# Projections in pieces of two matmuls, and ScalarE's reads of them two steps behind

## The edit

A projection of eight matmuls into one bank was two pieces of four; it is now four pieces of two, for every tile. All pieces, about twice as many entries of q, z and out, are spread over the same steps. ScalarE reads a step's results after the exp two steps on, where the step is at or behind the first step of tile 5's sel call and none of the steps s to s + 3 has index turns; elsewhere one step on as before, and never ahead of an earlier read.

```diff
+LATE_READS_FROM = 5
+LAST = 3
 def front_pieces(j):
-    return [("xT", j, 0, 1), ("qi", j, 0, 1)], [(k, j, w, half) for k in "qz" for w in range(2) for half in range(2)]
+    return [("xT", j, 0, LAST), ("qi", j, 0, LAST)], [(k, j, w, part) for k in "qz" for w in range(2) for part in range(LAST + 1)]
...
         if i_ >= MIX_APART:
-            b_.insert(4, ("mxT", i_ - 1, 0, 1))
+            b_.insert(2 * (LAST + 1), ("mxT", i_ - 1, 0, LAST))
...
-        second_ += [("out", i_ - 1, h, half) for h in range(2) for half in range(2)]
+        second_ += [("out", i_ - 1, h, part) for h in range(2) for part in range(LAST + 1)]
...
+READS = {}
+for s_ in sorted(FILL):
+    later_ = s_ >= FIRST["sel", LATE_READS_FROM] and not any(s_ + d in RELUS for d in (0, 1, 2, 3)) and s_ + 2 < len(STEPS)
+    at_ = s_ + 2 if later_ else s_ + 1
+    at_ = max([at_] + list(READS))
+    READS.setdefault(at_, []).extend(FILL[s_])
...
-            def project_job(key, half, lhs, rhs, c0, n, parts):
+            def project_job(key, part, lhs, rhs, c0, n, parts):
...
-                k0, k1 = (0, 8) if parts == 1 else (4 * half, 4 * half + 4)
+                k0, k1 = (0, 8) if parts == 1 else (2 * part, 2 * part + 2)
...
-            def silu_job(j, w, half):
+            def silu_job(j, w, part):
...
-                for kc in range(4 * half, 4 * half + 4):
+                for kc in range(2 * part, 2 * part + 2):
...
-                read_out_pieces(FILL.get(s - 1, ()))
+                read_out_pieces(READS.get(s, ()))
...
-            read_out_pieces(FILL.get(len(STEPS) - 1, ()))
+            read_out_pieces(READS.get(len(STEPS), ()))
```

More of the change, by code:

```diff
@@ L107 @@
 OPENING += [("hid", 1, 0, 0), ("kct", 0, 0, 0)] + FRONT[1][0] + [("hid", 1, 1, 0), ("cmpo", 1, 0, 0)]
-OPENING += [("qT", 0, w, 1) for w in range(2)] + QUERIES[1] + [("qiT", 1, 0, 1)]
+OPENING += [("qT", 0, w, LAST) for w in range(2)] + QUERIES[1] + [("qiT", 1, 0, LAST)]
 PROLOGUE = [p for p in OPENING if p[0] not in ("bias", "hid", "key", "cmpo", "kcs", "kct")]
 for w_ in range(2):
-    for half_ in range(2):
-        put(w_, "z", 1, w_, half_)
-EPILOGUE = [("mxT", NQ - 1, 0, 1)] + [("out", NQ - 1, h, half) for h in range(2) for half in range(2)]
+    for part_ in range(LAST + 1):
+        put(w_, "z", 1, w_, part_)
+EPILOGUE = [("mxT", NQ - 1, 0, LAST)] + [("out", NQ - 1, h, part) for h in range(2) for part in range(LAST + 1)]
 RELUS = {}
@@ L127 @@
     if i_ >= SELECT_LATE_FROM:
-        put(min(at_ + 9, s0 - 3), "nsT", i_, 0, 1)
+        put(min(at_ + 9, s0 - 3), "nsT", i_, 0, LAST)
     else:
-        put(d0 - 1 if i_ == 0 else d0 + max(0, min(7, n_ - 3)), "nsT", i_, 0, 1)
+        put(d0 - 1 if i_ == 0 else d0 + max(0, min(7, n_ - 3)), "nsT", i_, 0, LAST)
     at_ = min(max(at_ + 1, d0 + 1), last_)
@@ L134 @@
     if nxt_:
-        first_ += [("qT", i_ + 1, w, 1) for w in range(2)]
+        first_ += [("qT", i_ + 1, w, LAST) for w in range(2)]
     if i_ + 2 < NQ:
@@ L138 @@
         if i_ >= MIX_APART:
-            b_.insert(4, ("mxT", i_ - 1, 0, 1))
+            b_.insert(2 * (LAST + 1), ("mxT", i_ - 1, 0, LAST))
         elif i_ >= 1:
-            a_.insert(0, ("mxT", i_ - 1, 0, 1))
-        second_ += a_ + b_ + [("qiT", i_ + 2, 0, 1)]
+            a_.insert(0, ("mxT", i_ - 1, 0, LAST))
+        second_ += a_ + b_ + [("qiT", i_ + 2, 0, LAST)]
     elif i_ >= 1:
-        second_.append(("mxT", i_ - 1, 0, 1))
+        second_.append(("mxT", i_ - 1, 0, LAST))
     if i_ >= 1:
-        second_ += [("out", i_ - 1, h, half) for h in range(2) for half in range(2)]
+        second_ += [("out", i_ - 1, h, part) for h in range(2) for part in range(LAST + 1)]
     mid_ = min(last_, at_ + 2)
@@ L166, with job_of @@
 BEFORE = {}
-def job_of(kind, j, w, half):
+def job_of(kind, j, w, part):
     return (kind, j, 0) if kind == "z" else (kind, j, w)
@@ L180, in number_jobs @@
     begun = None
-    for kind, j, w, half in order:
-        key = job_of(kind, j, w, half)
+    for kind, j, w, part in order:
+        key = job_of(kind, j, w, part)
         if key not in BEFORE:
@@ L194, in number_jobs @@
                 in_bank[bank] = key
-        if half == 1 and (kind != "z" or w == 1):
+        if part == LAST and (kind != "z" or w == 1):
             JOB[key] = len(JOB)
@@ L763, in transpose_job @@
                 m.then_inc(p_F, 1)
-            def project_job(key, half, lhs, rhs, c0, n, parts):
+            def project_job(key, part, lhs, rhs, c0, n, parts):
                 bank = BANK[key]
-                if half == 0 or parts == 1:
+                if part == 0 or parts == 1:
                     bank_free(key)
-                k0, k1 = (0, 8) if parts == 1 else (4 * half, 4 * half + 4)
+                k0, k1 = (0, 8) if parts == 1 else (2 * part, 2 * part + 2)
                 for kc in range(k0, k1):
@@ L774, in project_job @@
                     m.then_inc(p_F, 1)
-            def silu_job(j, w, half):
-                if (w, half) == (0, 0):
+            def silu_job(j, w, part):
+                if (w, part) == (0, 0):
                     bank_free(("z", j, 0))
-                for kc in range(4 * half, 4 * half + 4):
+                for kc in range(2 * part, 2 * part + 2):
                     m = mm(FF[:, w, :], hT_b[:, kc, :], wQb[:, kc, 1024 * w + 512:1024 * w + 1024], kc == 0, kc == 7)
-                if (w, half) == (1, 1):
+                if (w, part) == (1, LAST):
                     m.then_inc(p_F, 1)
@@ L795, in index_products, with piece @@
                 m.then_inc(p_sc, 1)
-            def piece(kind, j, w, half):
+            def piece(kind, j, w, part):
                 if kind == "xT":
@@ L804, in piece @@
                 elif kind == "q":
-                    project_job((kind, j, w), half, hT_b, wQb, 1024 * w, 512, 2)
+                    project_job((kind, j, w), part, hT_b, wQb, 1024 * w, 512, LAST + 1)
                 elif kind == "z":
-                    silu_job(j, w, half)
+                    silu_job(j, w, part)
                 elif kind == "qiT":
@@ L823, in piece @@
                     e.wait_ge(a_F, READ["mxT", j, 0])
-                    project_job((kind, j, w), half, mixT, wOb, 512 * w, 512, 2)
+                    project_job((kind, j, w), part, mixT, wOb, 512 * w, 512, LAST + 1)
             def qk(s):
@@ L886, in pv @@
                 m.then_inc(p_pv, 1)
-            for kind, j, w, half in OPENING:
+            for kind, j, w, part in OPENING:
                 if kind == "bias":
@@ L903, in _ @@
                         e.wait_ge(v_KT, NT)
-                    piece(kind, j, w, half)
+                    piece(kind, j, w, part)
             compressed_done(e)
@@ L1074, in read_out_pieces @@
             def read_out_pieces(pieces):
-                for kind, j, w, half in pieces:
+                for kind, j, w, part in pieces:
                     if kind == "z":
-                        if (w, half) == (1, 1):
+                        if (w, part) == (1, LAST):
                             read_out_job((kind, j, 0))
-                    elif kind != "out" and half == 1:
+                    elif kind != "out" and part == LAST:
                         read_out_job((kind, j, w))
@@ L1107, in _ @@
                 elif kind not in ("bias", "key"):
-                    read_out_pieces([(kind, j, w, half)])
-                    if (kind, j, w, half) == ("q", 0, 1, 1):
+                    read_out_pieces([(kind, j, w, part)])
+                    if (kind, j, w, part) == ("q", 0, 1, LAST):
                         x_front(1)
```

## The program it belongs to

```python
def hybrid_layer(x, ...):
    h = rms_norm(x, norm_gain)
    (q_n, kc, vc, ks, vs, kw, vw, gate_logits, z_n,
     q_d, k_d, v_d, qi, ki, wi, z_d) = split_columns(einsum('bsd,dc->bsc', h, w_in), IN_WIDTHS)
    ...                                                     # RMSNorm and RoPE of queries and keys
    o_cmp, p_cmp = compressed_branch(qn, kc_cmp, vc_cmp)    # "cmp"
    sel_idx = selection_indices(p_cmp)
    o_sel = selected_branch(qn, ks_r, vs, sel_idx)          # "sel": 16 blocks of 64 keys
    o_win = window_branch(qn, kw_r, vw)                     # "win": 512 keys back
    o_nsa = (g0 * o_cmp + g1 * o_sel + g2 * o_win) * silu(z_n)
    o_dsa = dsa_branch(qd, kd, v_d, qi_r, ki_r, wi) * silu(z_d)   # "dsa": top 256 keys by an indexer
    return x + einsum('bsc,cd->bsd', concatenate([o_nsa, o_dsa]), w_out)
```

## Where the time went without the edit

| what | value |
|---|---|
| median of 3 runs | 1561.11 us |
| profiled execution, its own time | 1560.14 us |
| its span, slowest core | 1558.6 us (cores 1548.5 to 1558.6) |
| TensorE busy | 1169.0 us, 75% |
| VectorE busy | 1147.0 us, 74% |
| ScalarE busy | 1119.0 us, 72% |
| GpSimd busy | 729.2 us, 47% |
| chain that ended last | PE 39%, ACT 18%, DVE 16%, issue 13%, POOL 6% |

### Its profile

The page is one execution under the profiler, slowest core; times in us unless marked ns, Lnnn a source line. Parts: engine busy times, 40 slices in busy tenths (PEclk is TensorE's granted clock), DMA queues, the critical chain, the costliest instruction groups (busy, mean ns, idle before and its releaser), DMA issues.

```text
span 1558.6 us, 35414 instructions; the slowest of 8 cores (1548.5 to 1558.6 us)
## 1 busy us (share of the span) xinstructions
PE 1169.0 (75%) x10724; PEld 609.9 (39%) x10724; DVE 1147.0 (74%) x1895; ACT 1119.0 (72%) x1434; POOL 729.2 (47%) x854
## 2 busy tenths in 40 slices
PE   2766676765777777777877787787878878879795
PEld 1444444432333334343434343443434424435353
DVE  2666665277578788887989898897979879789600
ACT  3777773456667778676877778787887877789685
POOL 2567854778786565462727172533515226020201
PEclk9899998878899899797999999998999979989898
DMA  7677655210101100101010101010000000000001
GB/s 223 161 169 174 179 145 150 68 38 5 36 25 46 46 16 18 46 1 46 2 46 2 46 2 46 1 46 1 15 33 2 30 17 2 31 1 2 28 2 41
DMA packets 37620, 77.54 MB, mean 50 GB/s; under 512 B 6848, under 2 KB 16064, under 8 KB 37056
## 3 DMA queue, kind: packets, MB, share of 16 engines
q1 hardware_dynamic: 37440, 75.27, 17.4%
HBM read 66.87 MB, written 8.39 MB: 48 GB/s over the span
## 4 chain that ended last, share of the span: by engine, by line
PE 39%; ACT 18%; DVE 16%; issue 13%; POOL 6%; DMA 5%; ACTq 1%; DVEq 0%; SPq 0%; POOLq 0%
PE p_pp L642 23%; ACT s_ET L928 10%; PE p_ff L642 9%; DVE s_junk L1337 6%; PE p_oo L642 6%; ACT s_RR L928 2%; ACT s_junk L928 2%; DMA s_wst<-wO 2%; DMA s_wst<-w 2%; POOL s_ktmpb L1503 2%; DVE s_kbufa L1142 2%; DMA s_xta<-x_all 1%; POOL s_ktmp2a L1482 1%; PE p_ff L645 1%; DVE s_krota L1142 1%
## 5 line engine op out<-in xcount | busy, mean ns | idle before, releaser
L928 ACT ACTIVATE s_ET<-p_pp 128x1024 bf16<-128x1024 f32 x644 | 641.0, 1026 | 150.1 <-PE p_pp L642 144.0
L1337 DVE TENSOR_SCALAR_CACHE_REDUCE s_junk<-s_SC,s_thr 128x512 uint8<-128x512 f32 (+14 forms) x165 | 429.7, 2604 | 18.0 <-DVE s_thr L1147 0.2
L642 PEld LDWEIGHTS p_oo<-s_Vaug,s_ET 128*128 128x128 bf16 x4960 | 235.0, 100 | 178.5 <-issue 74.3
L642 PE MATMUL p_oo<-s_Vaug,s_ET 128*128 128x65 bf16 x4960 | 265.0, 198 | 15.0 <-ACT s_OwinA L928 6.1
L642 PE MATMUL p_pp<-s_QMT,s_KT 128*128 128x512 bf16 x544 | 168.2, 391 | 68.8 <-ACT s_ET L928 60.9
L642 PE MATMUL p_pp<-s_i,s_negd 128*128 128x512 bf16 x544 | 189.3, 434 | 0.0
L1503 POOL TENSOR_TENSOR s_OselA<-s_OselA,s_cfB 128x512 f32<-128x512 f32 x16 | 16.7, 1044 | 368.3 <-DVE s_SC L1142 211.5
L642 PE MATMUL p_pp<-s_QdT,s_KT 64*128 64x512 bf16 x544 | 120.2, 434 | 70.4 <-ACT s_ET L928 27.0
L642 PE MATMUL p_ff<-s_wQb,s_xhb 128*128 128x512 bf16 (+1 forms) x640 | 150.8, 369 | 18.8 <-ACT s_xhb L928 13.1
L1147 DVE TENSOR_SCALAR s_thr<-s_thr,s_widths 128x1 f32<-128x1 f32 x330 | 80.3, 243 | 36.6 <-DVE s_thr L1147 0.9
L642 PE MATMUL p_pp<-s_KT,s_QiT 64*128 64x512 bf16 (+1 forms) x284 | 58.6, 402 | 51.7 <-ACT s_ET L928 49.3
(11 more groups left out here) (184 smaller groups left out, 2182.7 us busy)
## 6 DMA issues: line engine op xcount, KB each, us to landing
s_xta<-x_all SPq DMA_DIRECT2D x32, 512.0 KB, 5.9
s_wst<-wQ SPq DMA_DIRECT2D x32, 291.5 KB, 5.4
s_wst<-w SPq DMA_DIRECT2D x32, 256.0 KB, 4.1
s_xt<-x_own SPq DMA_DIRECT2D x16, 512.0 KB, 3.7
s_xr<-x_own SPq DMA_DIRECT2D x16, 512.0 KB, 3.6
y<-s_xr SPq DMA_DIRECT2D x16, 512.0 KB, 2.6
s_wst<-wO SPq DMA_DIRECT2D x16, 256.0 KB, 4.2
s_csa<-cs_all SPq DMA_DIRECT2D x32, 64.0 KB, 2.1
```

The source lines that it names most:

```text
L642: return e.matmul(out, lhsT=lhsT, rhs=rhs, start=start, stop=stop, skip_group_check=True)
L928: return e.activation(out=out, in_=in_, func=func, **kw)
L1337: e.tensor_scalar(out=junk8[:, 0:n], in0=SC[:, 0:n], scalar1=thr[:, 0:1], scalar2=None, op0=ALU.is_ge, op1=ALU.add, accum_out=thr[:, 1:2]) ...
```

## A guess before measuring

From tile 5 on, TensorE and ScalarE were taken to race, VectorE close behind. Of about 32 us off TensorE's path, 25 us were counted after VectorE's cap and tiles without gain: 1561 - 25 = 1536 us, range 1515 to 1556.

## Timing with the edit

The edit saved 0.55% of the run time.

The changed kernel takes 1552.49 us (median of 4 runs, 1550.74 to 1553.28) against 1560.94 us before: ratio 0.9945, 95% interval 0.9933 to 0.9957, so 8.5 us faster. A gain of 25 us was forecast.

A forecast was written before the change was run, and what follows sets the result against it.

The forecast's parts named there:

- A read one step later finds its matmuls done, and the exp goes first: At ScalarE's reads from tile 5 on: reading later avoids its 0.94 us wait and TensorE's 1.07 us standstill at the transposes.
- About 32 us come off TensorE's path: Tiles 5 to 13: half to two thirds of some 55 us of standstill (63 reads at 0.9 us) goes.
- estimated 55 us of standstill: TensorE's standstill in tiles 5 to 13: seven jobs a tile outside the index turns, 63 reads at 0.9 us each.
- A piece of two matmuls holds up a step by half as much: ScalarE's read of a projection piece: about 0.5 us for two matmuls instead of 1.02 us for four.
- VectorE caps it ... which leaves about 36 us: VectorE's threshold search must end before the next tile's mask; spare time: 100.9 us of output-projection waits, less the last stretch's.
- the last stretch: The last 98 us, VectorE busy 12.42 us: no gain, and perhaps two output-projection waits near the longest (32.5 us).
- Tiles that already wait for the mask (13.7 us) gain nothing: Tiles where TensorE already waits for VectorE's mask, 13.7 us in all, were to get no faster.
- The rival, waits for banks that are read two steps late: TensorE waits for unread banks at qi, z, qiT: 27 waits of 2 us, 54 us, near 1583 us; slower 0.10.

## Afterwards

### Why the forecast of 1536 us was too low

The change made the kernel 8.5 us faster (ratio 0.9945, 0.9933 to 0.9957), where 25 us were forecast. The main cause: the loop from one tile's mask to the next became the limit as soon as TensorE ran ahead. In this loop the mask lets TensorE begin a tile's dsa call, the index turns at its start go through TensorE and ScalarE, and VectorE makes the index scores of them and searches for the next tile's threshold, which gives the next mask; in one such loop of 98.8 us the search took 62.5 us. With the search cut from eleven passes to nine in both kernels (two left out, so the thresholds are coarser), the same change was worth 47.0 us (1535.99 to 1488.96 us).

- **"A read one step later finds its matmuls done, and the exp goes first": right.** The read of the transposes starts without ScalarE's 0.94 us of waiting, and TensorE's 1.07 us behind it is gone; 0.54 us of waiting for that read came in its place. TensorE's waits for the exp fell from 148.3 to 69.4 us.
- **"About 32 us come off TensorE's path": too small.** With nine search passes, reads two steps behind, without the finer pieces, took off 48.7 us. Of the estimated 55 us of standstill (63 reads at 0.9 us) nearly all could be had, not half to two thirds.
- **"A piece of two matmuls holds up a step by half as much": nearly right, but no gain on top of the late reads.** A piece takes 0.59 us, against 1.02 us for four matmuls. Finer pieces alone, with nine passes, gave 23.4 us; added to the late reads they gave nothing measurable (1488.96 against 1487.34 us), as what they took off the waits for the exp (26.1 us) came back in good part as waits for banks (19.6 us).
- **"VectorE caps it ... which leaves about 36 us": this is the step that failed.** The cap was seen, its size was not: at 36 us it lay above the 32 us, so only 7 us were taken off. VectorE's spare time had been taken as its waits for the output projection in the kernel before, summed from 380 us to the end, less a guess of 65 us for the last stretch. By stretch these waits are 18.9 us from 330 to 600 us (where ScalarE's reads stay one step behind), nothing from 600 to 790 us, 11.6 us from 790 to 1460 us, and 70.3 us behind that. So only 11.6 us of this spare time stood where the late reads act. From the mask of tile 9 to that of tile 15 this core gained 7.2 us with the change: the 11.6 us of waiting went, and 6.2 us came back as longer waits for the relu of the index turns (21.5 to 27.7 us). The chain runs from the mask through those turns; that a TensorE held by the mask comes later to them is my reading, as no run changed the index turns by themselves.
- **"Tiles that already wait for the mask (13.7 us) gain nothing": too small a measure of how far the search already held the kernel.** With nine passes the kernel before was 25.3 us faster. The 13.7 us of waits were gone, and TensorE's busy time fell by 12.6 us (1169.0 to 1156.4 us) at a granted clock of 0.924 and 0.929 for the two dies instead of 0.915 and 0.914; no run takes the two apart.
- **The last stretch gains nothing: nearly right.** 97.6 us lay between the last mask's end and the end of the span on the slowest core before, 94.8 us on the slowest core after (1558.6 - 1461.0, 1551.1 - 1456.3); on the same core it shrank by 0.8 to 3.4 us.
- **The rival, waits for banks that are read two steps late: present, not decisive.** TensorE's waits for a bank whose result ScalarE had not yet read grew from 14.0 to 42.0 us. With nine passes they are as long, and the kernel is still 47.0 us ahead. With nine passes and late reads of pieces of four matmuls they are 22.4 us, and the time is level.

On occupancy: by the Trainium skill ("Perfetto Trace Analysis", section "Identifying the Most-Contended Engine"), occupancy names the engine to work on for VectorE, ScalarE and GpSimd. Here VectorE has the highest of the three, 74% before and after alike, and it holds most of the loop that the kernel met: the trace agrees. Its share of the chain went from 16% to 43% at this same occupancy; how soon it would be met stood in its waits, stretch by stretch.

### What to carry to other kernels

Before pricing a relief on one engine, find the next engine's spare time in the very stretches that are relieved: a sum over the whole span counted 36 us where 11.6 us stood. Ask too whether the next engine's chain runs back through the engine that is relieved, as this loop did: part of the spare time then comes back as waits. When two halves of a change each give the whole gain, a limit elsewhere is the first thing to suspect: shorten that other engine's work in the kernel before and in the one after, and the difference of the two shows what the change is worth without that limit (47.0 us here, against 8.5 us). Read a result so late that its producer has finished, and put the work that others wait for ahead of it: with nine passes that alone was worth 48.7 us.

### What the runs showed of the hardware

TensorE's wait was followed by a lower clock. The changed kernel waits 3.18 us for the mask of tile 14; in the windows view the granted clock was 1.00 up to and through that gap, and then fell (length, busy us of PE, PEld, DVE, ACT and POOL, clock, DMA):

```profile
1346.00:1350.00 4.00, 0.82 (x6) 0.29 (x5) 3.61 (x6) 0.72 (x1) 0.00 (x0) 1.00 0.00 0
1350.00:1353.00 3.00, 2.60 (x29) 1.40 (x28) 2.34 (x8) 2.22 (x3) 0.00 (x0) 0.59 0.46 175
1353.00:1361.00 8.00, 7.01 (x32) 1.70 (x30) 7.04 (x21) 5.52 (x7) 0.00 (x0) 0.51 0.26 81
```

At 0.51, the lower level (1.2 GHz), the same pair of score matmuls took 0.61 us that took 0.39 us at 2.4 GHz, for some 10 us. The kernel before, which came to this mask without a wait for it, shows 0.63 for 4 us (1362 to 1366 us on its slowest core, further on in the same call). The Trainium skill ("TensorE: Matmul & The Clock Gate", Part 1) describes a gate that can let through half of the clock pulses, by how busy the array was recently; the 0.51 agrees with the half. The mean clock of a die fell from 0.914 and 0.915 to 0.902 and 0.907 with the change, and is 0.926 and 0.927 with nine passes, where the mask is not waited for. That the wait itself brought the clock down was not tried apart. A lower clock did not by itself lengthen the changed kernel: in one timed execution cores 4 to 7 were granted 0.845 to 0.849 and took 1544.8 to 1551.7 us, in another 0.905 to 0.908 and took 1543.8 to 1551.1 us.
